# Decoder layer on eight cores: how the norm weights, the third tile's transposes and the Toeplitz blocks are made in the first stage

**Profiler page.** How to read it: one execution, slowest core, us unless ns; L and a number is a source line. 1 busy time by engine, 2 the same in 40 slices (tenths; PEclk the granted TensorE clock), 3 DMA queues, 4 the chain that set the end, 5 groups by cost and what they waited for, 6 DMA issues and landing times.

```text
span 858.8 us, 12508 instructions; the slowest of 8 cores (844.9 to 858.8 us)
## 1 busy us (share of the span) xinstructions
PE 801.3 (93%) x4119; PEld 383.5 (45%) x4192; DVE 440.6 (51%) x675; ACT 292.7 (34%) x575; POOL 86.7 (10%) x100
## 2 busy tenths in 40 slices
PE   1869889999999979999999999999999999999996
PEld 1424464444466434444444444444444444444443
DVE  2487476788746746676633323333233333325447
ACT  3482166567863534443111111111111111134444
POOL 6004232462000010000100001000010000000000
PEclk9998879999999989999999999999999999999999
DMA  9999933009792797454790008500085000002114
GB/s 193 287 214 156 211 62 66 1 2 194 135 168 44 130 158 126 79 111 78 116 162 1 1 1 122 99 1 1 1 123 99 1 0 1 1 1 98 50 73 172
DMA packets 86303, 75.98 MB, mean 88 GB/s; under 512 B 60928, under 2 KB 69376, under 8 KB 86112
## 3 DMA queue, kind: packets, MB, share of 16 engines
q0 software_dynamic: 21440, 42.11, 28.1%
q1 hardware_dynamic: 64800, 33.06, 17.9%
HBM read 82.01 MB, written 8.39 MB: 105 GB/s over the span
## 4 chain that ended last, share of the span: by engine, by line
PE 83%; DMA 8%; issue 3%; DVE 3%; ACT 2%; SPq 1%; POOL 1%; DVEq 0%; ACTq 0%; POOLq 0%
PE psA L601 40%; PE psB L601 39%; DMA sb_w_glu<-w_in 2%; DMA sb_hnT<-sb_hs 2%; DMA sb_h<-x 1%; DMA sb_win<-sb_aTT 1%; SPq L375 1%; PE psA L837 1%; PE psB L837 1%; ACT sb_junk L959 1%; PE psA L734 0%; PE psB L734 0%; PE psA L864 0%; DVE sb_ytmp L1421 0%; PE psB L864 0%
## 5 line engine op out<-in xcount | busy, mean ns | idle before, releaser
L1504 DVE TENSOR_TENSOR sb_h<-psB,sb_h 128x512 f32<-128x512 f32 x111 | 75.8, 690 | 63.9 <-PE psB L601 63.9
L959 ACT ACTIVATE sb_junk<-sb_h 128x1024 bf16<-128x1024 f32 x63 | 66.5, 1055 | 73.1 <-DVE sb_h L1504 53.6
L1637 DVE TENSOR_TENSOR sb_hmid<-psA,sb_sg 128x512 bf16<-128x512 f32 x45 | 31.1, 691 | 116.0 <-PE psA L601 106.3
L1207 ACT ACTIVATE sb_sg<-psB 128x512 f32<-128x512 f32 x44 | 26.3, 597 | 174.0 <-PE psB L601 168.8
L601 PE MATMUL psB<-sb_wd,sb_hmid 128*128 128x512 bf16 x353 | 85.0, 379 | 0.3
L601 PE MATMUL psA<-sb_hnT,sb_wu 128*128 128x512 bf16 x354 | 84.4, 379 | 0.4
L1207 ACT ACTIVATE sb_sg<-psA 128x512 f32<-128x512 f32 x44 | 26.2, 597 | 170.3 <-PE psA L601 170.3
L601 PE MATMUL psA<-sb_hnT,sb_wg 128*128 128x512 bf16 x346 | 82.3, 379 | 1.5 <-DMA sb_hnT<-sb_hs 1.1
L601 PE MATMUL psA<-sb_wd,sb_hmid 128*128 128x512 bf16 x339 | 82.3, 379 | 1.4 <-DVE sb_hmid L1637 1.1
L1637 DVE TENSOR_TENSOR sb_hmid<-psB,sb_sg 128x512 bf16<-128x512 f32 x43 | 29.7, 691 | 104.4 <-PE psB L601 101.2
L601 PE MATMUL psB<-sb_hnT,sb_wg 128*128 128x512 bf16 x344 | 82.4, 379 | 0.4
(11 more groups left out here) (192 smaller groups left out, 945.1 us busy)
## 6 DMA issues: line engine op xcount, KB each, us to landing
out<-sb_yb SPq DMA_DIRECT2D x15, 512.0 KB, 2.6
sb_h<-x SPq DMA_DIRECT2D x8, 512.0 KB, 12.8
sb_h<-x POOLq DMA_DIRECT2D x8, 512.0 KB, 37.1
sb_wg<-ffn_w_gate_up POOLq DMA_DIRECT2D x2, 1536.0 KB, 14.4
sb_wu<-ffn_w_gate_up POOLq DMA_DIRECT2D x2, 1536.0 KB, 22.1
sb_wd<-ffn_w_down POOLq DMA_DIRECT2D x2, 1536.0 KB, 28.7
sb_w_glu<-w_in POOLq DMA_DIRECT2D x4, 512.0 KB, 23.1
sb_w_uv<-w_in POOLq DMA_DIRECT2D x2, 1024.0 KB, 10.5
```

Source lines behind the costliest of these rows:

```text
L959: i = act.activation(out=junk[:], in_=k.h[:, g, :], func=AF.Square, accum_out=k.stat_t[:, si, g:g + 1])
L1207: act.activation(out=k.sgb[m % 2][:], in_=b.f32(), func=AF.Silu).then_inc(b.out, 1)
L1504: i = dve.tensor_tensor(out=k.h[:, g, hf * 512:(hf + 1) * 512], in0=b.f32(), in1=k.h[:, g, hf * 512:(hf + 1) * 512], op=ALU.add)
L1637: dve.tensor_tensor(out=k.hmid[i % 2][:, c, :], in0=b.f32(), in1=k.sgb[m % 2][:], op=ALU.mult).then_inc(b.out, 1)
```

**Starting point.**

| | us |
|---|---|
| three runs | 856.83, 872.62 (median), 930.05 |
| the profiled execution | 859.84 |
| its span, slowest core | 858.8 |
| spans of the eight cores | 844.9 to 858.8 |
| TensorE busy | 801.3 (93%) |
| VectorE / ScalarE / GpSimd busy | 440.6 (51%) / 292.7 (34%) / 86.7 (10%) |
| chain that ended last | PE 83%, DMA 8%, issue 3%, DVE 3%, ACT 2% |

**Computes.**

```python
def reference(x, mem, ...):
    hn = rmsnorm(x, norm_mix_g)                       # (4, 4096, 1024)
    z = hn @ w_in + b_in                              # 2048 columns
    za, zg, zu, zv = jnp.split(z, [512, 1024, 1536], axis=-1)
    a = za * jax.nn.sigmoid(zg)
    a = causal_depthwise_conv(a, conv_w, conv_b)      # width 31, 512 channels
    conv_out = silu(layernorm(a, conv_ln_g, conv_ln_b))
    v = layernorm(gelu(zv), gm_ln_g, gm_ln_b)
    gm_out = gelu(zu) * (tril(gm_w_s) @ v + gm_b_s)   # per head, chunks of 128 positions
    h = x + concat([conv_out, gm_out]) @ w_out
    h = h + cross_attention(rmsnorm(h, norm_xa_g), rmsnorm(mem, mem_norm_g), ...)
    h = h + swiglu(rmsnorm(h, norm_ffn_g), ffn_w_gate_up, ffn_w_down)
    return rmsnorm(h, final_norm_g)
```

**Patch.**

- The norm's weights are no longer broadcast from HBM to 128 partitions by a 512 KB DMA: 8 x 128 values are loaded, split by VectorE into three bf16 parts, and spread by 24 matmuls of TensorE into two banks, from which VectorE copies them to `gb1`.
- The mask is loaded once (128 x 128) and broadcast in the operand, not loaded eight times; the product with it stands in tile 2 instead of tile 1.
- Tile 2 is transposed by TensorE inside tile 1's GLU, its banks evicted by VectorE; the DMA transposes are left for tile 3.
- The Toeplitz blocks of channel blocks 0 and 2 are spread by ScalarE, in tiles 2 and 3; VectorE keeps 1 and 3.
- The halo's sum of squares stands ahead of the norms of tile 2, and GpSimd's weight loads are put into another order.

```diff
-    k.mask_d = din("maskT", [128, 8, 128])
+    k.mask_d = din("maskT", [128, 128])
...
+    k.g8 = tile("g8", R6 + 12 * KB, [128, 128], F32)
+    k.g8r = [tile("g8r%d" % i, R6 + 12 * KB + 512 * (i + 1), [128, 128], F32) for i in range(2)]
+    k.g8b = [tile("g8b%d" % i, R6 + 13 * KB + 512 + 256 * i, [128, 128], BF16) for i in range(2)]
+    k.g8b.append(tile("g8b2", R6 + 10 * KB, [128, 128], BF16))
...
+    sp.dma_start(out=k.g8[0:8, :], in_=k.g_mix_d.rearrange("(j t) -> j t", j=8)).then_inc(k.ld_g8, 16)
     rows(0)
     rows(1)
-    sp.dma_start(out=k.gb1[:], in_=k.g_mix_d.partition_broadcast(128)).then_inc(k.ld_gb1, 16)
     rows(2)
     rows(3)
     sp.dma_start(out=k.vec[:], in_=k.vec_d).then_inc(k.ld_vec, 16)
@@ -370,9 +378,9 @@
     rows(6)
     rows(7)
 
-    for g in range(8, NSUB):
+    for g in range(12, NSUB):
         sp.wait_ge(k.hs.sem, k.hs.count(0, g))
-        sp.dma_start_transpose(out=k.hnT1[:, :, g * 128:(g + 1) * 128], in_=rows1(k, g)[:]).then_inc(k.tr_x[g - 8], 16)
+        sp.dma_start_transpose(out=k.hnT1[:, :, g * 128:(g + 1) * 128], in_=rows1(k, g)[:]).then_inc(k.tr_x[g - 12], 16)
 
     windows(sp, k, 0)
 
...
-    for i in range(4):
-        pool.wait_ge(k.tr_x[i], 16)
-    pool.dma_start(out=k.w_uv[:, 4:8, :], in_=w_in_v[:, 4:8, 1024:2048]).then_inc(k.ld_win["uv1"], 16)
-
-    pool.wait_ge(k.tbd.sem, k.tbd.count(0, 3))
-    pool.dma_start(out=k.tc[:, 0], in_=k.tz_d[:, 2]).then_inc(k.ld_tz[1], 16)
-
     pool.wait_ge(k.rstd.sem, k.rstd.count("halo"))
-    pool.wait_ge(k.ld_gb1, 16)
+    pool.wait_ge(k.hs.sem, k.hs.count(0, 0))
     i = pool.tensor_scalar(out=k.xhalo[0:32, :], in0=k.xhalo[0:32, :], scalar1=k.stath[0:32, 8:9], scalar2=None, op0=ALU.mult)
     i.then_inc(k.hsx.sem, k.hsx.hit("scaled"))
     pool.wait_ge(k.hsx.sem, k.hsx.count("scaled"))
     i = pool.tensor_tensor(out=k.hsh[0:32, :], in0=k.xhalo[0:32, :], in1=k.gb1[0:32, :], op=ALU.mult)
     i.then_inc(k.hsx.sem, k.hsx.hit("gained"))
-    for i in range(4, 8):
-        pool.wait_ge(k.tr_x[i], 16)
-    pool.dma_start(out=k.w_uv[:, 0:4, :], in_=w_in_v[:, 0:4, 1024:2048]).then_inc(k.ld_win["uv0"], 16)
+
+    for g in range(8, 12):
+        b, n = k.r1.find("A1", g)
+        pool.wait_ge(b.full, n + 1)
+    pool.dma_start(out=k.w_uv[:, 4:8, :], in_=w_in_v[:, 4:8, 1024:2048]).then_inc(k.ld_win["uv1"], 16)
 
     pool.wait_ge(k.hs.sem, k.hs.count(0, NSUB - 1))
     pool.wait_ge(k.hsx.sem, k.hsx.count("gained"))
     pool.memset(k.tbd_t[2][:].rearrange("p r c t -> p (r c t)").bitcast(F32), 0.0).then_inc(k.zero.sem, k.zero.hit(2))
+
+    pool.wait_ge(k.tbda.sem, k.tbda.count(0, 3))
+    pool.dma_start(out=k.tc[:, 0], in_=k.tz_d[:, 2]).then_inc(k.ld_tz[1], 16)
+    for i in range(4):
+        pool.wait_ge(k.tr_x[i], 16)
+    pool.dma_start(out=k.w_uv[:, 0:4, :], in_=w_in_v[:, 0:4, 1024:2048]).then_inc(k.ld_win["uv0"], 16)
     pool.wait_ge(k.tbd.sem, k.tbd.count(1, 3))
     pool.dma_start(out=k.tc[:, 1], in_=k.tz_d[:, 3]).then_inc(k.ld_tz[2], 16)
     windows(pool, k, 1)
...
     pe.wait_ge(k.ld_ident, 16)
+
+    pe.wait_ge(k.gsplit.sem, k.gsplit.count(2))
+    for hf in range(2):
+        b, n = k.r1.take("gain", hf)
+        for j in range(4):
+            sel = k.identb[0:8, 4 * hf + j:4 * hf + j + 1].broadcast_to([8, 128])
+            for m in range(3):
+                i = pe.matmul(b.t[:, j * 128:(j + 1) * 128], lhsT=sel, rhs=k.g8b[m][0:8, :], start=(m == 0), stop=(m == 2))
+        i.then_inc(b.full, 1)
     for s in range(4):
         A1(0, s)
     for t in range(NT1):
         for s in range(4):
-            if t < 2:
+            if t < 3:
                 made(k.r1, "A1", 4 * t + s)
             else:
-                pe.wait_ge(k.tr_x[4 * t + s - 8], 16)
+                pe.wait_ge(k.tr_x[s], 16)
...
+            if t == 1 and c in (1, 2):
+                A1(2, 2 * c - 2)
+                A1(2, 2 * c - 1)
...
+        if ch in (0, 2):
+            pe.wait_ge(k.tbda.sem, k.tbda.count(ch, 3))
+        else:
+            pe.wait_ge(k.tbd.sem, k.tbd.count(ch, 3))
         for g in range(2):
...
+    def spread(ch, q):
+
+        if k.tbda.n:
+            act.wait_ge(k.tbda.sem, k.tbda.n)
+        t0 = 32 * (q % 2)
+        i = act.activation(out=k.tbd_t[ch][32 * q:32 * q + 32, :, :, t0:t0 + 32], in_=k.tc[32 * q:32 * q + 32, 0, :, :, :],
+                           func=AF.Copy)
+        i.then_inc(k.tbda.sem, k.tbda.hit(ch, q))
...
+    act.wait_ge(k.ld_xh, 16)
+    act.wait_ge(k.stat.sem, k.stat.n)
+    i = act.activation(out=k.junk1[0:32, :], in_=k.xhalo[0:32, :], func=AF.Square, accum_out=k.stath[0:32, 0:1])
+    i.then_inc(k.stat.sem, k.stat.hit("halo"))
     finish(0, 8, 12)
+    finish_h(0, 1, "halo", 32)
     for c in range(4):
         sigmoid(1, c)
         square1(12 + c)
     finish(0, 12, 16)
-    act.wait_ge(k.ld_xh, 16)
-    act.wait_ge(k.stat.sem, k.stat.n)
-    i = act.activation(out=k.junk1[0:32, :], in_=k.xhalo[0:32, :], func=AF.Square, accum_out=k.stath[0:32, 0:1])
-    i.then_inc(k.stat.sem, k.stat.hit("halo"))
-    finish_h(0, 1, "halo", 32)
...
+
+
+            if t == 2:
+                if c == 0:
+                    act.wait_ge(k.ld_tz[0], 16)
+                    act.wait_ge(k.zero.sem, k.zero.count(0))
+                for q in ((0,), (1, 2), (3,), ())[c]:
+                    spread(0, q)
+            else:
+                if c == 0:
+                    act.wait_ge(k.ld_tz[1], 16)
+                    act.wait_ge(k.zero.sem, k.zero.count(2))
+                spread(2, c)
...
-    dve.wait_ge(k.ld_gb1, 16)
-
+
+    dve.wait_ge(k.ld_g8, 16)
+    for m in range(3):
+        src = k.g8 if m == 0 else k.g8r[m - 1]
+        if m > 0:
+            dve.wait_ge(k.gsplit.sem, k.gsplit.count("rest", m))
+        i = dve.tensor_copy(out=k.g8b[m][0:8, :], in_=src[0:8, :])
+        i.then_inc(k.gsplit.sem, k.gsplit.hit(m))
+        if m < 2:
+            dve.wait_ge(k.gsplit.sem, k.gsplit.count(m))
+            i = dve.tensor_tensor(out=k.g8r[m][0:8, :], in0=src[0:8, :], in1=k.g8b[m][0:8, :], op=ALU.subtract)
+            i.then_inc(k.gsplit.sem, k.gsplit.hit("rest", m + 1))
+    for hf in range(2):
+        b = full(k.r1, "gain", hf)
+        i = dve.tensor_copy(out=k.gb1[:, hf * 512:(hf + 1) * 512], in_=b.f32())
+        i.then_inc(b.out, 1)
+
+    for hf in range(2):
+        out(k.r1, "gain", hf)
...
+            if t == 1 and c >= 2:
+                transposed1(4 + 2 * c)
+                transposed1(5 + 2 * c)
             glu(t, c)
-            if t == 1 and c == 3:
-                dve.wait_ge(k.ld_tz[0], 16)
-                dve.wait_ge(k.zero.sem, k.zero.count(0))
-                expand(0)
+
             if t == 2 and c == 1:
                 halo_transposed()
+                dve.wait_ge(k.ld_wst, 16)
+                dve.wait_ge(k.ld_mask, 16)
+                i = dve.tensor_tensor(out=k.wsT_t[:], in0=k.wst_f[:], in1=k.mask_f[:].unsqueeze(1).broadcast_to([128, 8, 128]),
+                                      op=ALU.mult)
+                i.then_inc(k.wsT.sem, k.wsT.hit())
+
+                dve.wait_ge(k.ld_tz[0], 16)
                 dve.wait_ge(k.zero.sem, k.zero.count(1))
                 expand(1)
-            if t == 1 and c == 2:
-                dve.wait_ge(k.ld_wst, 16)
-                dve.wait_ge(k.ld_mask, 16)
-                i = dve.tensor_tensor(out=k.wsT_t[:], in0=k.wst_f[:], in1=k.mask_f[:], op=ALU.mult)
-                i.then_inc(k.wsT.sem, k.wsT.hit())
             if t == 2 and c == 2:
                 halo_glu()
-            if t == 3 and c == 0:
-                dve.wait_ge(k.ld_tz[1], 16)
-                dve.wait_ge(k.zero.sem, k.zero.count(2))
-                expand(2)
```

More of the change, by code:

```diff
@@ L157, in load @@
         return nc.alloc_semaphore("ld_" + name)
-    k.ld_ident, k.ld_vec, k.ld_gb1, k.ld_bs, k.ld_bv = (load(n) for n in ("ident", "vec", "gb1", "bs", "bv"))
+    k.ld_g8 = load("g8")
+    k.ld_ident, k.ld_vec, k.ld_bs, k.ld_bv = (load(n) for n in ("ident", "vec", "bs", "bv"))
     k.ld_x = [load("x%d" % g) for g in range(NSUB)]
@@ L178, in declare @@
     k.tr_P = [nc.alloc_semaphore("tr_P%d" % i) for i in range(2)]
-    k.tr_x = [nc.alloc_semaphore("tr_x%d" % i) for i in range(8)]
+    k.tr_x = [nc.alloc_semaphore("tr_x%d" % i) for i in range(4)]
     def flag(name):
@@ L186, in declare @@
     k.zero, k.tbd = flag("toeplitz_zeroed"), flag("toeplitz_spread")
+    k.gsplit = flag("gain_split")
+    k.tbda = flag("third_toeplitz_spread")
     k.stat, k.lnr, k.rstd = flag("sum_of_squares"), flag("log_mean_square"), flag("rstd_ready")
@@ L245, in declare @@
     k.wst_f = tile("wst_f", R4 + 20 * KB, [128, 8, 128], F32)
-    k.mask_f = tile("mask_f", R4 + 24 * KB, [128, 8, 128], F32)
+    k.mask_f = tile("mask_f", R4 + 24 * KB, [128, 128], F32)
     k.hsh = tile("hsh", R4 + 28 * KB, [128, D], BF16)
@@ L726, in pe_program @@
                 pe.wait_ge(b.out, n)
-        pe.wait_ge(k.tbd.sem, k.tbd.count(ch, 3))
+        if ch in (0, 2):
+            pe.wait_ge(k.tbda.sem, k.tbda.count(ch, 3))
```

(5 more changed lines are left out.)

**Effect.** The edit hardly moved the run time (+0.3%).

| | before | after |
|---|---|---|
| median, 20 runs each | 859.80 us | 861.18 us |
| lowest run | 855.16 us | 857.91 us |
| profiled execution / span of its slowest core | 859.84 / 858.8 us | 861.51 / 860.2 us |
| TensorE busy | 801.3 us | 809.2 us |
| VectorE / ScalarE busy | 440.6 / 292.7 us | 442.4 / 307.5 us |

The ratio of after to before is 1.003, 95% interval 1.0016 to 1.0045: slower by about 2.6 us. The two busy times of TensorE can't be compared to the microsecond: the trace before lacks some of its records (4,119 matmuls beside 4,192 weight loads; after, 4,248 of each).

A forecast was written before the change was run, and what follows sets the result against it. After the first 100 us or so TensorE was taken as nearly always busy, so an earlier first convolution shortens the kernel. Gains of 1 and net 3 us, about 4 to 5 from 857 to 860, gave 855 us, range 847 to 868.

The forecast's parts named there:

- Norm weights ready at about 13 us, no sooner: At the kernel's start: small load, VectorE operations, 24 matmuls and two copies in series make the norm weights ready no sooner.
- the next rows some 2 us earlier: In the wait for scaled rows (19.4 us): 512 KB taken from saturated queues brings them some 2 us earlier, 1 counted.
- Tile 2's wait for the DMA transposes: TensorE's second wait in the first 100 us or so, 6.0 us for tile 2's DMA transposes, was to go.
- the slow start behind it: First matmuls of tile 2: seven took 3.15 us where 24 took 6.60; about 1.2 us to be gained.
- TensorE's own transposes: 32 more transposes on TensorE for tile 2, 0.61 us for eight, costing 2.4 us in all.
- 2 us of waiting: TensorE waits some 2 us in tile 1, since scaling of those rows and four more evictions lie on VectorE.
- net 3 us: Tile 2: gain of 3 us left from the removed wait and slow start after TensorE's added transposes and waiting.
- The windows' last copy: Before the convolution, TensorE waits 4.2 us for windows; their last copy, 11.65 us, starts earlier with little change in length.
- The strongest way to the other side: ScalarE's wait before the next sigmoids delays tile 3's GLU and windows; gain lost plus about 3 us, giving 862 us.

**Why the prediction was wrong.**

Forecast were 855 us and a gain of 4 to 5 us; measured were 861.2 us, inside the range of 847 to 868 us, but a loss of 0.3% in place of the gain. **The main cause: in the changed kernel the convolution's start is set by the copies into the windows, not by the GLU, and these copies land later than before.** TensorE's wait for the first of them went from a mean of 4.1 us over the eight cores to 7.5 us, while the GLU ended at the same time (95.3 and 95.4 us), so the convolution began at 102.9 and not at 99.3 us. With one 1 MB weight load moved from ahead of the window copies to behind them, the changed kernel's wait fell to 1.3 us, the convolution began at 96.0 us, and the kernel took 0.9960 of the time of before.

Why the copies land later can be read from GpSimd's DMA queue, in means over the cores. Before, a 512 KB Toeplitz load was issued at 64.0 us and had landed at 75.1 us, long before the 1 MB load behind it. Now it is issued at 80.3 us, directly ahead of the 1 MB load. That load, issued at 80.2 us before and 81.0 us now, landed at 91.1 and at 94.2 us, and the last of the copies that the convolution's start waits for at 99.2 and at 102.8 us. That is part of the delay and not all of it: with the Toeplitz load issued at 70.6 us again in the changed kernel, the last of these copies landed at 100.6 us, and the time did not measurably fall.

Point by point:

- *Norm weights ready at about 13 us, no sooner; the next rows some 2 us earlier, of which 1 us counts.* The first part was right: VectorE began to scale rows at 13.19 us (before: 12.17). Row blocks 2 and 3 came 2.7 to 3.4 us earlier (ScalarE squared them at 12.62 and 15.82 us, not at 15.98 and 18.50). But only 0.1 us of it reached TensorE: the first GLU matmul started at 24.83 us against 24.95, since the chain of scaling, transposing and evicting four blocks had already begun 1 us later and runs in series on VectorE.
- *Tile 2's wait for the DMA transposes goes, and the slow start behind it; against that stand TensorE's own transposes and 2 us of waiting; net 3 us.* This step failed first: the GLU ended no earlier. The slow start was undersized: from tile 2's first matmul to the halo's transposes inside it the time fell from 74.45 - 64.56 = 9.9 us to 72.96 - 65.96 = 7.0 us. But tile 2 itself started later, 65.96 against 64.56 us in the profiled core, 65.4 against 62.3 us in the mean. The sum had VectorE's added evictions and a 2 us wait; it left out the reordering of the halo. That makes ScalarE finish tile 2's norms about 1.1 us later after tile 1's start (51.24 - 44.57 = 6.7 us against 50.17 - 44.55 = 5.6 us), and lets GpSimd multiply the halo's rows just while VectorE scales row blocks 8 to 11: the two pairs took 3.34 and 4.02 us in place of 2.48 and 2.44. (The kernel before has such a collision too, 3.34 us for blocks 12 and 13, but while TensorE is busy with tile 2.) With GpSimd's work put behind those blocks, tile 2 started 2.5 us earlier and the GLU ended 2.1 us earlier than in the changed kernel on the same chip; that is 2.8 us earlier than before the change, about the net 3 us of the sum.
- *The windows' last copy starts earlier with the GLU, and little changes in its length.* This step decided the sign. The copy did start earlier, 88.94 against 90.81 us, but took 16.68 us and not 11.65. Around it stand a 1 MB weight load and two Toeplitz loads of 512 KB. Before, one Toeplitz load was issued at 65.78 us, and the queues were full; now they stand still at 60 to 64 us and nearly so at 80 to 84 us (DMA share 0.00 and 0.11, before 1.08 and 1.13), and all three loads are issued between 81.06 and 82.49 us, when ScalarE's spread of block 0 releases the first of them; the other two stand behind it in GpSimd's program. Copies and loads then share full queues until after the GLU. That also takes what the GLU gains: with the halo's products later it ended at 92.5 us, but TensorE then waited 7.9 us, and the convolution still began at 100.4 us, against 99.3 us before the change.
- *The strongest way to the other side: ScalarE waits, in front of its sigmoids, for a load that comes only after block 0 is spread.* The wait is there (4.5 us in the trace after, ending at 88.97 us), and 862 us was near the measured time, but by luck: TensorE was busy without a gap from 66 to 96 us on that core, so the GLU lost nothing by it, and the convolution's first windows come from ahead of that wait. With the load issued at 70.6 us and not at 80 us the changed kernel stayed at 1.0035, and with it made late in the kernel before that one stayed at 0.9992. So the late load alone is not shown to be the cause.

The Trainium skill, page "DMA: Bandwidth & Descriptors", section "Queues, rings and completion order", says that each DMA engine goes round between the queues that have work for it. The trace agrees in so far as loads on GpSimd's queue held up SyncE's queue too: its 392 KB window copy, issued at 82.98 us in both kernels, landed after 9.4 us and not 4.0, and from 88 to 91 us both queues moved about 0.4 MB. From 83.6 to 87.8 us, though, only the Toeplitz load moved (0.51 MB) and nothing of that copy; no run here shows why.

What stays open is how the loss divides among the parts of the change. The halo's products have the clearest share: put later, they brought the loads 2.3 us forward, the copies and the convolution's start 1.5 us, and the mean span of the eight cores from 854.7 to 852.6 us (851.8 us before the change, on the same chip); by the slowest core, 1.0012 against 1.0020, this is not clear of noise. Undoing ScalarE's spread gave 1.0044 and undoing all of the halo's part 1.0054. That each of these frees one thing and puts the time back on another engine would fit, but is not shown. The new norm weights and the mask were never undone alone. Nor does moving the 1 MB load help without the change: in the kernel before it gave 1.0027. The Toeplitz load and the window copies were then issued right behind the last of tile 3's DMA transposes, which landed 8.4 us after its issue and not 4.2, and TensorE waited 3.80 us for it on the slowest core.

**What to carry to other kernels.**

When a wait for a transfer ends a stage, work out the stage's end from the queue: what stands ahead of that transfer, when each piece is issued, and what releases it. Compute finished earlier counts only as far as it brings that copy forward: with the GLU ending 2.1 us earlier, the convolution began 1.5 us earlier here. A load moved to a later release point can pile up with others in front of the one copy that is waited for. A change that frees DMA time may earn it only when the loads are reordered with it: the same move of one load gave 0.9960 with the change and 1.0027 without.

**What the runs showed of the hardware.**

- GpSimd and VectorE held each other up. A scaling of 128 x 1024 values (two inputs from SBUF) took 1.24 to 1.29 us on one core with GpSimd idle, and up to 2.83 us beside GpSimd's product of the halo's rows; GpSimd's own first operation took 3.46 us and not 2.85. The Trainium skill, page "SBUF — State Buffer", section "Who interferes with whom", says that a VectorE instruction with two SBUF inputs contends with a GpSimd instruction that reads SBUF; it calls the ports that the two share an exclusive lock. The trace agrees that they contend. As for the lock, the second pair fits (the instruction of 2.83 us ended about 1.1 us after GpSimd's product), but the first pair grew by only 0.86 us beside an operation of 3.46 us, which is less than a full block.
- ScalarE needed 1.89 to 1.91 us to spread a quarter of a Toeplitz block (32 x 2048 bf16), VectorE 0.64 to 0.69 us.
- DMA transposes took longer with more copies under way. Tile 3's four took SyncE's queue 7.0 us to issue in the changed kernel and 12.88 us in the kernel before, where loads of 1 MB and 512 KB were issued 1 to 2 us ahead of them. The last of them landed 4.2 us after its issue there, and 8.4 us after it where a Toeplitz load and window copies were issued right behind it.
